# Last pair of experts of a mixture-of-experts block: both gate-up products first, then both down products

**Profile.** How to read it: one execution, slowest core, us unless ns; L and a number is a source line. 1 busy time by engine, 2 the same in 40 slices (tenths; PEclk the granted TensorE clock), 3 DMA queues, 4 the chain that set the end, 5 groups by cost and what they waited for, 6 DMA issues and landing times.

```text
span 1226.4 us, 14781 instructions
## 1 busy us (share of the span) xinstructions
PE 1151.3 (94%) x5808; PEld 538.9 (44%) x5808; DVE 427.4 (35%) x826; ACT 213.7 (17%) x393; POOL 54.7 (4%) x70
## 2 busy tenths in 40 slices
PE   5899998998999999998989999989898999999896
PEld 5456887844434434333334333434333333333332
DVE  7869864444222222223222222222222222222222
ACT  3413444302111111111111111111110111111111
POOL 3830000001000000000000000000000000000000
PEclk9899999999999999999999999999999999999999
DMA  9833132667999999999999999999999999999993
GB/s 349 260 101 140 70 137 95 246 265 284 428 427 428 429 428 430 428 428 428 428 429 429 428 428 429 428 428 429 429 429 429 428 430 429 428 428 428 429 428 131
DMA packets 48148, 444.52 MB, mean 362 GB/s; under 512 B 7792, under 2 KB 9968, under 8 KB 23184
## 3 DMA queue, kind: packets, MB, share of 16 engines
q1 hardware_dynamic: 47392, 441.65, 86.5%
q10 hardware_dynamic: 720, 2.36, 0.8%
HBM read 442.68 MB, written 1.31 MB: 362 GB/s over the span
## 4 chain that ended last, share of the span: by engine, by line
PE 57%; DMA 37%; DVE 3%; ACT 1%; issue 0%; SPq 0%; ACTq 0%; DVEq 0%
DMA ring<-w_gate_up 23%; PE bank L1412 23%; DMA rest<-w_gate_up 12%; PE bank L1428 9%; PE bank L1262 5%; PE bank L1231 3%; PE bank L1378 3%; PE bank L1385 3%; PE bank L1311 2%; PE bank L1419 2%; DMA ring<-coef_rows 1%; PE bank L1305 1%; PE bank L1218 1%; PE bank L1252 1%; PE bank L1187 1%; PE bank L1282 1%
## 5 line engine op out<-in xcount | busy, mean ns | idle before, releaser
L1412 PE MATMUL bank<-ring,rest 128*64 128x512 f32 x1536 | 354.4, 601 | 18.1 <-DMA ring<-w_gate_up 17.8
L1412 PEld LDWEIGHTS bank<-ring,rest 128*64 128x64 f32 x1536 | 109.3, 138 | 238.6 <-issue 194.0
L500 ACT ACTIVATE rest<-bank 128x256 f32<-128x256 f32 (+2 forms) x198 | 94.2, 492 | 535.4 <-PE bank L1419 331.0
L1428 PE MATMUL bank<-ring,rest 128*64 128x512 f32 x768 | 175.4, 598 | 0.0
L1412 PE MATMUL bank<-rest 128*64 128x512 f32 x512 | 125.7, 601 | 19.6 <-DMA rest<-w_gate_up 19.6
L1055 DVE COPY rest<-bank 64x512 f32<-64x512 f32 x32 | 21.9, 683 | 318.3 <-PE bank L1428 318.3
L1030 DVE TENSOR_SCALAR rest<-bank 64x512 f32<-64x512 f32 x64 | 43.7, 683 | 179.2 <-PE bank L1412 179.2
L659 ACT ACTIVATE rest<-rest 64x512 f32<-64x512 f32 x64 | 40.0, 625 | 364.8 <-DVE rest L1030 364.8
L1378 PE MATMUL bank<-rest 128*128 128x128 f32 x544 | 94.2, 303 | 1.3 <-DVE rest L1020 1.3
L1378 PEld LDWEIGHTS bank<-rest 128*128 128x128 f32 x544 | 72.6, 195 | 44.8 <-issue 40.5
L1428 PEld LDWEIGHTS bank<-ring,rest 128*64 128x64 f32 x768 | 50.8, 136 | 88.8 <-issue 85.0
(11 more groups left out here) (252 smaller groups left out, 787.5 us busy)
## 6 DMA issues: line engine op xcount, KB each, us to landing
ring<-w_gate_up SPq DMA_DIRECT2D x96, 2048.0 KB, 25.5
ring<-w_down SPq DMA_DIRECT2D x48, 2048.0 KB, 28.7
rest<-w_gate_up SPq DMA_DIRECT2D x32, 2048.0 KB, 25.5
rest<-w_down SPq DMA_DIRECT2D x16, 2048.0 KB, 28.7
ring<-w_in SPq DMA_DIRECT2D x19, 1024.0 KB, 7.8
ring<-w_out SPq DMA_DIRECT2D x4, 1024.0 KB, 5.9
rest<-b_tr SPq DMA_DIRECT2D x1, 2048.0 KB, 16.9
ring<-coef_rows ACTq DMA_DIRECT2D x1, 2048.0 KB, 17.9
```

What stands on the lines that cost most here:

```text
L500: copy = lambda o, i, **k: nc.scalar.activation(o, i, ACT.Copy, **k)
L1412: ins = mm(banks[4 + ch][CAP * half:CAP * half + CAP, :], here[:, kt, CAP * b:CAP * b + CAP], slot(q, kt)[:, D * half + 512 * ch:D * half ...
L1428: ins = mm(banks[7][CAP * half:CAP * half + CAP, :], acT[:, kt, :], w[:, 512 * half:512 * half + 512], start=kt == 0, stop=kt == KT - 1)
```

**Old kernel.**

| | us |
|---|---|
| median of 3 runs | 1225.62 (1225.0 to 1229.4) |
| the profiled execution's own time | 1228.32 |
| its span in the profile | 1226.4 |
| TensorE busy | 1151.3 (94%) |
| VectorE busy | 427.4 (35%) |
| ScalarE busy | 213.7 (17%) |
| DMA | 444.52 MB, mean 362 GB/s |
| expert matmuls on L1412 (gate-up), L1428 (down) | 480.1, 233.9 |

**Task.**

```python
gu = xb @ w_gate_up[e] + b_gate_up[e]          # 1024 x 2048 weights
gate, up = gu[:, :D_EXPERT], gu[:, D_EXPERT:]
gate = jnp.minimum(gate, 7.0)
up = jnp.clip(up, -7.0, 7.0)
act = gate * jax.nn.sigmoid(1.702 * gate) * (up + 1.0)
y = act @ w_down[e] + b_down[e]                # 1024 x 1024 weights
...
out = zeros.at[row_tok].add(ys * row_w[:, None])   # x + out is the result
```

**Modification.** The last two experts (30 and 31) leave the loop and get code of their own. Their weights are loaded in the order gate-up of 30, gate-up of 31, down of 30, down of 31. The last transfer is split into two of 1 MB with a semaphore each. Expert 31 uses banks 6 and 4 for its gate-up product, bank 5 for its transposed activation and bank 6 for its down product, and has its own `acT_last`. The scatter of experts 28 and 29 is placed after the first four gate-up matmul groups of expert 30. No rows are gathered for a next pair. Experts 28 and 29 are written out after the loop instead of within it. The result is stored in four transfers of 256 KB. `rows_of` and `onehots_of` only adapt the counts for further passes.

```diff
+        PEN = EXPERTS - 2
+        PEN_Q, PEN_G = PEN % GROUP, PEN // GROUP
+        STREAM = [(PEN, u) for u in range(KT)] + [(PEN + 1, u) for u in range(KT)]
+        STREAM += [(PEN, u) for u in range(KT, UNITS)] + [(PEN + 1, u) for u in range(KT, UNITS)]
...
-            with sp.Fori(1, GROUPS) as g:
+            with sp.Fori(1, GROUPS - 1) as g:
                 for q in range(GROUP):
                     for u in range(0, UNITS, 2):
                         refill(g * GROUP + q, g * GROUP + q, q, u)
+            for q in range(PEN_Q):
+                for u in range(0, UNITS, 2):
+                    refill(PEN_G * GROUP + q, PEN_G * GROUP + q, q, u)
+            for i in range(0, 2 * UNITS, 2):
+                e, u = STREAM[i]
+                sp.wait_ge(M["unit_used"], PEN * UNITS + i + 2 - SLOTS)
...
+                if i < 2 * UNITS - 2:
+                    sp.dma_start(place, src).then_inc(landed(PEN_Q, i), 16)
+                else:
+                    sp.dma_start(place[:, 0:SLOT], src[:, 0:SLOT]).then_inc(landed(PEN_Q, i), 16)
+                    sp.dma_start(place[:, SLOT:2 * SLOT], src[:, SLOT:2 * SLOT]).then_inc(M["last_unit"], 16)
...
-            for t in range(TT):
-                sp.wait_ge(S["summed"], 2 * t + 2)
-                sp.dma_start(o_rows[:, t, :], x1[:, t, :]).then_inc(S["out_stored"], 16)
-            sp.wait_ge(S["out_stored"], 16 * TT)
+            for n in range(4):
+                t, ch = n // 2, slice(512 * (n % 2), 512 * (n % 2) + 512)
+                sp.wait_ge(S["summed"], n + 1)
+                sp.dma_start(o_rows[:, t, ch], x1[:, t, ch]).then_inc(S["out_stored"], 16)
+            sp.wait_ge(S["out_stored"], 16 * 4)
...
+            def last_pair():                                  # TensorE
...
+                BOTH = lambda kts: [(ch, kt) for ch in range(2) for kt in kts]
+                pe.wait_ge(M["sel_ready"], PEN + 1)
+                bias(0, banks[4])
+                bias(1, banks[5])
+                pe.wait_ge(M["xT"], EXPERTS)
+                gate_up(PEN, [(0, kt) for kt in range(4)], (4, 5))
+                pe.wait_ge(M["y_low"], PEN + 1)
+                pe.wait_ge(M["y_high"], PEN + 1)
+                for bank in range(4):
+                    scatter_bank(bank)
+                gate_up(PEN, [(1, kt) for kt in range(4)] + BOTH((4, 5)) + BOTH((6, 7)), (4, 5))
+                pe.wait_ge(M["sel_ready"], PEN + 2)
+                bias(0, banks[6])
+                pe.wait_ge(M["clipped"], 2 * PEN + 1)
+                bias(1, banks[4])
+                gate_up(PEN + 1, [(0, 0), (0, 1)], (6, 4))
+                act_transposed(PEN, 0, banks[7])
+                gate_up(PEN + 1, [(1, 0), (1, 1)], (6, 4))
+                act_transposed(PEN, 1, banks[7])
+                pe.wait_ge(M["gw_ready"], PAIRS)
+                for t in range(TT):
+                    ins = transpose(banks[5][:, SEQ + P * t:SEQ + P * t + P], GW[:, t, :, :].rearrange("p u r -> p (u r)"), ident[:, :])
+                ins.then_inc(M["swt"], 1)
+                gate_up(PEN + 1, BOTH((2, 3)) + BOTH((4, 5)) + BOTH((6, 7)), (6, 4))
+                pe.wait_ge(M["actT"], 2 * PEN + 2)
+                down(PEN, range(4), acT, banks[7])
+                act_transposed(PEN + 1, 0, banks[5])
+                pe.wait_ge(M["scatter_w"], PAIRS)
+                act_transposed(PEN + 1, 1, banks[5])
+                down(PEN, range(4, KT), acT, banks[7])
+                pe.wait_ge(M["actT"], 2 * PEN + 4)
+                down(PEN + 1, range(KT), acT_last, banks[6])
+
+            with pe.Fori(2, GROUPS - 1) as g:
                 for q in range(GROUP):
                     expert(0, g, q)
+            for q in range(PEN_Q):
+                expert(0, PEN_G, q)
+            last_pair()
             last_scatter(0)
```

More of the change, by code:

```diff
@@ L157, in build @@
             "onehots sel_ready gathered xT gw_ready swt scatter_w up_gate half_done gmin clipped sigm act_ready act_trans actT "
-            "y_low y_high unit_used iota_ready").split()}
+            "y_low y_high unit_used iota_ready last_unit").split()}
         w_in = a["w_in"][0].rearrange("(k p) n -> p k n", p=P)
@@ L283, in build @@
         acT = part(XT_flat, 6400, 512).rearrange("p (k r) -> p k r", k=KT)
+        acT_last = part(XT_flat, 4096, 512).rearrange("p (k r) -> p k r", k=KT)
         ysb = part(XT_flat, 5120, 1024)
@@ L380, in table, with rows_of, onehots_of @@
                 link(ins)
+        PEN = EXPERTS - 2
+        PEN_Q, PEN_G = PEN % GROUP, PEN // GROUP
+        STREAM = [(PEN, u) for u in range(KT)] + [(PEN + 1, u) for u in range(KT)]
+        STREAM += [(PEN, u) for u in range(KT, UNITS)] + [(PEN + 1, u) for u in range(KT, UNITS)]
+        PLACE = {eu: i for i, eu in enumerate(STREAM)}
+        def rows_of(p):
+            return 0 if isinstance(p, int) else p * (EXPERTS + 2) - 2
+        def onehots_of(p):
+            return 0 if isinstance(p, int) else p * (PAIRS + 1) - 1
         def kept(d):
@@ L472, in _ @@
                         refill(g * GROUP + q, g * GROUP + q, q, u)
+            for q in range(PEN_Q):
[4 more added lines that the diff above has]
+                sp.wait_ge(M["unit_used"], PEN * UNITS + i + 2 - SLOTS)
+                place = slot_at((PEN_Q * UNITS + i) % SLOTS)
+                if u < KT:
+                    src = wgu[e:e + 1, P * u:P * (u + 2), :].rearrange("o (p i) n -> p (o i n)", i=2)
+                else:
+                    src = wdn[e:e + 1, 2 * P * (u - KT):2 * P * (u - KT + 2), :].rearrange("o (p i) n -> p (o i n)", i=4)
+                if i < 2 * UNITS - 2:
+                    sp.dma_start(place, src).then_inc(landed(PEN_Q, i), 16)
+                else:
+                    sp.dma_start(place[:, 0:SLOT], src[:, 0:SLOT]).then_inc(landed(PEN_Q, i), 16)
+                    sp.dma_start(place[:, SLOT:2 * SLOT], src[:, SLOT:2 * SLOT]).then_inc(M["last_unit"], 16)
             sp.wait_ge(S["passes_known"], 1)
@@ L646, in first_rows @@
                 for k in range(2):
-                    act.wait_ge(M["gathered"], p * 34 + k + 1)
+                    act.wait_ge(M["gathered"], rows_of(p) + k + 1)
                     copy(XeT[0][:, 4 * k:4 * k + 4, :].rearrange("p k r -> p (k r)"), banks[6 + k][:, :]).then_inc(M["xT"], 1)
@@ L671, in expert @@
                     copy(SW, banks[4][:, 256:512]).then_inc(M["scatter_w"], 1)
-                act.wait_ge(M["gathered"], p * 34 + g * GROUP + q + 3)
+                act.wait_ge(M["gathered"], rows_of(p) + g * GROUP + q + 3)
                 rows = XeT[(q // 2 + 1) % 2][:, 4 * b:4 * b + 4, :]
@@ L676, in expert @@
                 copy(ysb[CAP * b:CAP * b + CAP, 512:1024], banks[7][CAP:2 * CAP, :]).then_inc(M["y_high"], 1)
+            def last_pair():
+                for e, cols, from_bank in ((PEN, acT, banks[7]), (PEN + 1, acT_last, banks[5])):
+                    for ch in range(2):
+                        act.wait_ge(M["gmin"], 2 * e + ch + 1)
+                        sl = slice(512 * ch, 512 * ch + 512)
+                        nc.scalar.activation(m_sig[:, sl], m_gate[:, sl], ACT.Sigmoid, scale=1.702).then_inc(M["sigm"], 1)
+                        act.wait_ge(M["act_trans"], 2 * e + ch + 1)
+                        copy(cols[:, 4 * ch:4 * ch + 4, :],
+                             from_bank[:, 256 * ch:256 * ch + 256].rearrange("p (k r) -> p k r", k=4)).then_inc(M["actT"], 1)
+                    if e == PEN:
+                        act.wait_ge(M["swt"], PAIRS)
+                        copy(SW, banks[5][:, 256:512]).then_inc(M["scatter_w"], 1)
+                act.wait_ge(M["unit_used"], EXPERTS * UNITS - 4)
+                copy(ysb[0:CAP, 512:1024], banks[7][CAP:2 * CAP, :]).then_inc(M["y_high"], 1)
+                act.wait_ge(M["unit_used"], EXPERTS * UNITS)
+                copy(ysb[CAP:2 * CAP, 512:1024], banks[6][CAP:2 * CAP, :]).then_inc(M["y_high"], 1)
             first_rows(0)
-            with act.Fori(0, GROUPS) as g:
+            with act.Fori(0, GROUPS - 1) as g:
                 for q in range(GROUP):
                     expert(0, g, q)
+            for q in range(PEN_Q):
+                expert(0, PEN_G, q)
+            last_pair()
             act.wait_ge(S["passes_known"], 1)
@@ L1074, in _, with last_pair @@
             V.tensor_copy(cnt_int, cnt_max).then_inc(S["passes_known"], 1)
-            with dve.Fori(0, GROUPS) as g:
+            def last_pair():
+                for t in range(TT):
+                    for u in range(2):
+                        ins = V.tensor_scalar(GW[:, t, u, :], iota2, rank[:, t, PEN + u:PEN + u + 1], wgt[:, t, PEN + u:PEN + u + 1],
+                                              ALU.is_equal, ALU.mult)
+                ins.then_inc(M["gw_ready"], 1)
+                for e, used, where in ((PEN, 0, (4, 5)), (PEN + 1, KT, (6, 4))):
+                    dve.wait_ge(M["unit_used"], PEN * UNITS + used + 1)
```

(79 more changed lines are left out.)

**Outcome.** About level: a run takes 0.41% less time than it did.

| | before | after |
|---|---|---|
| median | 1229.28 us (14 runs, 1225.0 to 1232.03) | 1223.26 us (14 runs, 1221.27 to 1225.34) |
| ratio, 95% interval | | 0.9959 (0.9946 to 0.9972) |
| profiled execution, its span | 1228.32 us, 1226.4 us | 1221.55 us, 1219.7 us |
| TensorE busy | 1151.3 us | 1145.5 us |

The ratio means 5.0 us less, with 3.4 to 6.6 us as the interval; the medians differ by 6.0 us. Of the three runs that stood ahead of the prediction, two are the shortest of the fourteen (1225.0 and 1225.62 us).

A forecast was written before the change was run, and what follows sets the result against it. The weight stream, at 427 to 430 GB/s until 1194 us, was taken to bound the kernel where the change acts. 1225.6 minus 6.7 (down product) minus 0.7 (stores) gave 1218.2 us, range 1215.0 to 1222.5.

The forecast's parts named there:

- the base: Time of the kernel before, taken as 1225.6 us, from which the predicted savings were subtracted.
- the 6.7 us at the end of the last down product: End of expert 31's down product: predicted at 1206.2 us instead of 1212.9, 6.7 us saved.
- The stream: Weight loads: scatters in expert 30's gate-up delay releases, but about five transfers are queued, so it should not run dry.
- The rival: Last four experts: new code fetched behind queued weights stops TensorE 25.5 us; about 1230 us; slower by over 0.5%: chance 0.05.
- The last landing: End of the weight stream: 4.2 MB at 429 GB/s after 1194.6 us, so the last transfer lands near 1204.4 us.
- With the split, 1.8 us of down product remain: After the last landing: only half of one down product is left, 1.8 us, ending at 1206.2 us.
- Short waits should not lower: TensorE's clock: granted 1.00 even where it was busy 11.62 of 15 us, so short waits should not lower it.
- The stores, 0.7 us: Final output: 1 MB at about 204 GB/s seems rate-limited; starting with the first quarter 0.86 us earlier gives about 0.7 us.

**Why the prediction was wrong.**

The prediction was 1225.6 - 6.7 - 0.7 = 1218.2 us, with 1222.5 us as the upper end; 1223.26 us was measured. The direction was right: the kernel is 5.0 us faster (3.4 to 6.6), and **the main cause is the order of the last pair's loads and products**. With everything of the change except the order (and the banks and the place of the scatter that go with it) the ratio to before is 0.9996 (0.9971 to 1.002), and the last down product ends 101.3 us behind a fixed DMA issue (that of the down weights of expert 29; below, the mark), against 100.8 us before and 96.1 us with the order changed. Two terms of the sum were mis-sized: the base, 1225.6 us, and the 6.7 us at the end of the last down product, which were 4.6 or, in another execution, 3.2.

1. **The base.** The sum began at 1225.6 us, the median of three runs from 1225.0 to 1229.4. Fourteen runs give 1229.28. These 3.7 us are most of the 5.1 us by which the time was missed: from 1229.28 the same sum gives 1221.9 us. No step of the change is in them, and what moves the runs is open. Of 55 further runs of the kernel before, the nine of 1222.5 to 1225.3 us had a mean granted clock of 0.985 to 0.989, the seven above 1232 us one of 0.979 to 0.986; that goes together and shows no cause.

2. **The stream, that it would not run dry though the scatters delay releases.** Right: 426 and 429 GB/s in the two windows of 15 us in which the scatters and the releases behind them fall, against 427 and 430 before. The rival, that TensorE stands still for a landing time of 25.5 us while the new code is fetched, did not come: from 1120 us on its longest wait was 1.9 us.

3. **The last landing, predicted at 1204.4 us.** For the kernel before this is what its trace has (issue at 1172.57, 31.8 us to landing). After the change it was 1205.9 us, 1.2 us later when both are counted from the mark. Writing the code out alone does not do it (landing within 0.1 us of before), and in the changed kernel the split does not either (with the transfer whole it landed at the same place to 0.2 us); with everything but the order it came 0.6 us later. What does is open. (The 7.09 us called the gate-up product of the last expert were the second half of it, since the gate-up matmuls took 480.1 us for 32 experts, 15 us each; no term hangs on it.)

4. **"With the split, 1.8 us of down product remain".** This is the step of the mechanism that failed. TensorE ended 2.7 us after the last landing, at 1208.6 us, since it was late itself. It stood 1.9 us for the second half of the last expert's activation. ScalarE worked in the order of its code: first sigmoid, copy of the first transposed half, second sigmoid. The copy needs TensorE's first transposes, and these stand in TensorE's queue behind four down steps of expert 30 that wait for weights until 1191.2 us. So the second sigmoid, whose input from VectorE was begun at 1191.2 us and there by 1191.9 us, ran at 1195.9 us. I had counted TensorE's work against the stream and not gone through the chain of the three engines' queues. And even without that wait the tail is not 1.8 us behind the last transfer but 7.1 us behind the one ahead of it, which lands 5 us earlier: with the wait taken away the down product ended 95.6 us behind the mark instead of 96.1, one execution each. So of the 2.0 us by which the product ended later than predicted (94.1 us behind the mark), about 1.2 are the later landing and 0.9 the tail.

5. **"Short waits should not lower" the clock.** It held in the profile of the changed kernel and not in another execution of the same kernel: behind the waits of 1.3 and 1.9 us (TensorE busy 4.8 of 8 us) the granted clock fell to the 1.2 GHz level for some 3 us, with 0.65 as the mean of 4 us. The down product then ended at 97.5 us instead of 96.1, 1.4 us later. The row that I went by held two waits, of 2.4 and 1.3 us, at a granted clock of 1.00; at the same place it fell to 0.57 as the mean of 4 us in the kernel before with four stores instead of two, and in the trace of the kernel before itself it fell behind four other waits of 2.4 us, to 0.57 to 0.67. Those falls cost nothing at the end, as the weights came later still; the one behind the last waits does. The Trainium skill, on the page "TensorE: Matmul & The Clock Gate", section "HAM oscillation — how this bites in real kernels", says that gaps in TensorE's work can send the clock back to half rate; the traces here agree (behind the last two waits 0.65, 0.65 and 0.57 as means of 4 us in three executions), and the first profile of the changed kernel, with the same two gaps, shows that they need not.

   So 6.7 us predicted for the product's end are 4.6 us without the fall and 3.2 us with it.

6. **The stores, 0.7 us.** Wrong in reason. I read 207 and 201 GB/s as the rate of the stores, but these were means over slices that also hold idle time: in slices of 0.26 us the same bytes move at 347 to 425 GB/s. Four stores alone give a ratio of 0.9990 (0.9976 to 1.0004), and in the trace they end later, not earlier (5.5 us of waiting for them instead of 3.7). With the two stores put back into the changed kernel the stretch behind the last addition was 6.1 us, with four it was 5.9 and 5.6. Yet this stretch is 2.4 us shorter than before (5.9 against 8.3), a gain that was not in the sum. The stores do not set it: they were done 1.0 to 4.5 us before the end in all ten traces. The branches around three skipped passes do. Before, two of TensorE's took 3.5 and 6.1 us, and the second ended 3 us after the stores; in every kernel of the new order TensorE had one long branch of 3.5 to 3.9 us, begun before the last addition, and VectorE came last, after standing 2.3 to 3.1 us in its own. Why the new code has one long branch less is open. The Trainium skill, "Runtime: NRT & Kernel Launch", section "Instruction fetch mechanics", says that code comes in blocks of 16 KiB through DMA, and that a taken branch to a block that is not there has to wait for it. The records agree as far as they go: packets of 16 KB fall into the long branches, three into that of 6.1 us; no run here isolates their share.

Together, at the mark: -4.6 us at the down product and -2.4 us at the end make 7.1 us (rounded) in the first pair of profiles, and 3.2 + 2.8 = 6.0 us in the execution with the lower clock. The measured 5.0 us (3.4 to 6.6), and 6.4 us (4.3 to 8.5) for the same kernel on another chip, both allow the second; only the other chip's allows the first. That these sums come near the predicted 7.4 us is luck: a gain at the end that was not in the sum stands in for what is missing at the product.

**What to carry to other kernels.**

Where a stream of weights ends the kernel, order the last loads so that what arrives last needs the least arithmetic; it was worth 4.6 us here, and splitting the last transfer or the stores nothing that could be measured. Before changing the last stores, look at what ends last: here it was a branch of TensorE or VectorE around code that is skipped, and not a store. Then walk the in-order queues of all engines through the new schedule: a copy placed ahead of a sigmoid on ScalarE made a loop over three engines that cost TensorE 1.9 us, and in some executions its clock as well. Compare ends by a fixed event late in the stream, since the median of three runs moved by 3.7 us when more were taken.

**What the runs showed of the hardware that was not expected.**

- The granted clock fell behind two waits of 1.3 and 1.9 us in three of four executions that had them, and in none of two where the second was 0.54 us or less; 14 or 15 matmuls were done in 4 us instead of 21. Behind single waits of 2.4 us in the weight stream it fell in some places and not in others, in the same execution: four times in the kernel before.
- A branch around a skipped pass took 0.2 us or 3.4 to 8.1 us on TensorE, at the end of the same kernels. The long ones of the old order ended the kernel, 3 us after the stores.
- Small stores can end on one late DMA engine: with four stores in the old order 15 engines reported the last one within 4.1 us of the first byte and the sixteenth after 7.6 us (3.9 and 7.7 us in the other kernel of the old order that had four stores). In the changed kernel all 16 had reported within 4.7 us.
- Both times the late engine coincided with instruction packets of 16 KB that took 1.6 to 2.6 us each. Four such packets during the weight stream did not move its last landing.
